# A hybrid decoder block on eight cores: three moves around buffers and loads, and the last LN step of two row tiles split between ScalarE and GpSimd

### What is the reference?

```
def layer_norm(x, g, b):
    mu = mean(x); xc = x - mu
    return xc * rsqrt(mean(xc * xc) + 1e-5) * g + b

x = layer_norm(ALPHA*x + 0.5*swiglu(x, ffn1_w_in, ffn1_w_out), ln1_g, ln1_b)
mix = token_mixer(x, ...)        # gated causal convolution || S5 diagonal state space
x = layer_norm(ALPHA*x + mix, ln2_g, ln2_b)
x = layer_norm(ALPHA*x + 0.5*swiglu(x, ffn2_w_in, ffn2_w_out), ln3_g, ln3_b)
e = (p @ ple_w_in) * sigmoid(x @ ple_w_gate)
x = layer_norm(ALPHA*x + e, ln4_g, ln4_b)
```

### What was edited?

1. Gelu. `rotate_out` of the last quarter (q = 3) takes its temporaries from V[:, 0:4] and V[:, 4:8], which quarters 0 and 1 no longer need but for column 127; the temporaries are columns 0 to 126. The first gelu waits for three rotate_outs, not four.
2. Start. The x_t load of th = 1 comes in two halves too, each with its semaphore. In the units of f = 0 of the first FFN the 16 matmuls go k 0-3 of both h first, then k 4-7 of both h, and the wait for the second half stands before the ninth.
3. x. In the first half SyncE waits for the last FFN unit before it loads row tile 1 and those behind it.
4. End. For m = 1, l = 3, s = 5 and 6, VectorE's last step is gone. ScalarE multiplies the tile in place by the power (`end_scaled`; tile 5 between t7's work and the square of tile 6, tile 6 behind the gate of tile 7), and GpSimd adds the bias in place, in its own order right behind the power of the same tile, and counts `s_y`.

```
@@ SyncE, GpSimd
+                        elif s == 1:
+                            full(sp, ("f", 0, 0, NF - 1, 1))
...
             pool.tensor_tensor(st[:, 5:6], st[:, 3:4], MHALF, ALU.pow).then_inc(s_rstd, 1)
+            if (m, ln, s) in SHARED_ENDS:      # [(1, 3, 5), (1, 3, 6)]
+                pool.wait_ge(s_tr, SHARED_ENDS.index((m, ln, s)) + 1)
+                x = X[:, s, :].rearrange("p (a b) -> p a b", a=16)
+                pool.tensor_tensor(x, x, GB4[1], ALU.add).then_inc(s_y, 1)
...
-        load_xt(0, 1)
+        for h, s_half in enumerate((s_xt[1], s_xt_k[1])):
+            pool.dma_start(out=XT[:, 4 * h:4 * h + 4, 512:1024],
+                           in_=xt_d[0, 1].rearrange("p (k c) -> p k c", k=8)[:, 4 * h:4 * h + 4, :]).then_inc(s_half, 16)
@@ TensorE, ffn_unit
-            for h in range(2):
-                for k in range(8):
-                    if (m, st, f, th, h, k) == (0, 0, 0, 0, 0, 4):
-                        pe.wait_ge(s_xt_k, 16)
+            hk = [(h, k) for h in range(2) for k in range(8)]
+            if (m, st, f) == (0, 0, 0):
+                hk.sort(key=lambda i: i[1] // 4)
+            for h, k in hk:
+                if (m, st, f, h, k) == (0, 0, 0, 0, 4):
+                    pe.wait_ge(s_xt_k[th], 16)
...
@@ ScalarE
+        def end_scaled(m, l, s):
+            n = tile_no(m, l, s)
+            act.wait_ge(s_t, SHARED_ENDS.index((m, l, s)) + 1)
+            act.wait_ge(s_rstd, n + 1)
+            act.activation(out=X[:, s, :], in_=X[:, s, :], func=AF.Identity, scale=LNS[n % 2][:, 5:6]).then_inc(s_tr, 1)
...
                 if q == 0:
-                    act.wait_ge(s_sbf, 4 * m + 4)
+                    act.wait_ge(s_sbf, 4 * m + 3)
...
+                if (m, s) == (1, 7):           # behind gate(1, 7)
+                    end_scaled(1, 3, 6)
             elif kind == "pe" and key[2] != 5:
+                if key[1:] == (1, 6):
+                    end_scaled(1, 3, 5)
                 square(key[1], 3, key[2], None)
@@ VectorE
+            if (m, l, s) in SHARED_ENDS:
+                ins.then_inc(s_t, 1)           # L1077; no ln_out for these tiles
...
-            t0, t1 = TR[0][:, :, :, 0:127], TR[1][:, :, :, 0:127]
+            t0, t1 = [t[:, :, :, 0:127] for t in (TR if q < 3 else (V[:, 0:4], V[:, 4:8]))]
```

More of the change, by code:

```diff
@@ L196, in tile_no @@
     return LN_N[m, ln, s]
+SHARED_ENDS = [(1, 3, 5), (1, 3, 6)]
 def build_program():
@@ L352, in build_program @@
     s_xt = [sem("xt_loaded%d" % i) for i in range(2)]
-    s_xt_k = sem("xt_second_half_loaded")
+    s_xt_k = [sem("xt_second_half_loaded%d" % i) for i in range(2)]
     s_last = sem("last_half_tile_done")
@@ L370, in build_program @@
     s_rstd = sem("rstd_done")
+    s_t = sem("product_for_shared_end")
+    s_tr = sem("shared_end_scaled")
     s_vs = sem("mixer_variance_scaled")
@@ L481, in rstd @@
             pool.tensor_tensor(st[:, 5:6], st[:, 3:4], MHALF, ALU.pow).then_inc(s_rstd, 1)
+            if (m, ln, s) in SHARED_ENDS:
+                pool.wait_ge(s_tr, SHARED_ENDS.index((m, ln, s)) + 1)
+                x = X[:, s, :].rearrange("p (a b) -> p a b", a=16)
+                pool.tensor_tensor(x, x, GB4[1], ALU.add).then_inc(s_y, 1)
         load_f(0, 0, 0, (0,))
-        for h, s_half in enumerate((s_xt[0], s_xt_k)):
+        for h, s_half in enumerate((s_xt[0], s_xt_k[0])):
             pool.dma_start(out=XT[:, 4 * h:4 * h + 4, 0:512],
@@ L594, in ffn_unit @@
             take(key)
-            for h in range(2):
-                for k in range(8):
-                    if (m, st, f, th, h, k) == (0, 0, 0, 0, 0, 4):
-                        pe.wait_ge(s_xt_k, 16)
-                    ins = pe.matmul(bank(key, h), lhsT=w[:, k, 128 * h:128 * h + 128], rhs=XT[:, k, th * 512:(th + 1) * 512],
-                                    start=k == 0, stop=k == 7)
+            hk = [(h, k) for h in range(2) for k in range(8)]
[4 more added lines that the diff above has]
+                    pe.wait_ge(s_xt_k[th], 16)
+                ins = pe.matmul(bank(key, h), lhsT=w[:, k, 128 * h:128 * h + 128], rhs=XT[:, k, th * 512:(th + 1) * 512],
+                                start=k == 0, stop=k == 7)
             ins.then_inc(s_full, 1)
@@ L1076, in ln_sum @@
                 dve.wait_ge(s_gb4, 32 * (m + 1))
-            chain(dve.scalar_tensor_tensor(out=t, in0=x, scalar=st[:, 1:2], in1=gain, op0=ALU.add, op1=ALU.mult))
+            ins = dve.scalar_tensor_tensor(out=t, in0=x, scalar=st[:, 1:2], in1=gain, op0=ALU.add, op1=ALU.mult)
+            if (m, l, s) in SHARED_ENDS:
+                ins.then_inc(s_t, 1)
+            else:
+                chain(ins)
             if l in (0, 2):
@@ L1081, in ln_out @@
         def ln_out(m, l, s):
+            if (m, l, s) in SHARED_ENDS:
+                return
             n = tile_no(m, l, s)
```

### What does the profiler show before the change?

The page is one execution under the profiler, slowest core; times in us unless marked ns, Lnnn a source line. Parts: engine busy times, 40 slices in busy tenths (PEclk is TensorE's granted clock), DMA queues, the critical chain, the costliest instruction groups (busy, mean ns, idle before and its releaser), DMA issues.

```text
span 1444.6 us, 20274 instructions; the slowest of 8 cores (1438.8 to 1444.6 us)
## 1 busy us (share of the span) xinstructions
PE 1403.3 (97%) x7152; PEld 655.7 (45%) x7152; DVE 709.4 (49%) x1162; ACT 419.5 (29%) x606; POOL 157.5 (11%) x230
## 2 busy tenths in 40 slices
PE   5999999999999999999999999999999999999995
PEld 2444444444444444444444444444444444444442
DVE  1688534389568221235752122435866752122577
ACT  2112323431325311124331111334232451111433
POOL 1110000000003011011320100000000221100022
PEclk9999999999999999999999999999999999999998
DMA  9985950324823598371497993012375319763211
GB/s 142 150 139 112 160 146 1 86 47 77 141 61 59 97 164 136 57 103 30 91 173 145 208 172 59 0 59 52 66 122 113 59 33 167 131 123 44 44 56 61
DMA packets 52576, 140.28 MB, mean 97 GB/s; under 512 B 20992, under 2 KB 29184, under 8 KB 47360
## 3 DMA queue, kind: packets, MB, share of 16 engines
q0 software_dynamic: 32768, 106.96, 45.4%
q1 hardware_dynamic: 19712, 32.03, 6.8%
HBM read 235.45 MB, written 10.49 MB: 170 GB/s over the span
## 4 chain that ended last, share of the span: by engine, by line
PE 87%; DVE 8%; DMA 2%; issue 2%; ACT 1%; POOL 0%; DVEq 0%; ACTq 0%; POOLq 0%
PE psall L599 40%; PE psall L612 21%; PE psall L662 4%; PE psall L748 4%; PE psall L784 4%; DVE arena L1023 3%; PE psall L773 2%; PE psall L753 2%; PE psall L761 2%; PE psall L650 2%; DMA arena<-x_t 2%; PE psall L580 1%; PE psall L669 1%; DVE arena L1286 1%; PE psall L796 1%
## 5 line engine op out<-in xcount | busy, mean ns | idle before, releaser
L599 PE MATMUL psall<-arena 128*128 128x512 bf16 x2816 | 614.7, 380 | 18.3 <-DMA arena<-x_t 15.4
L599 PEld LDWEIGHTS psall<-arena 128*128 128x128 bf16 x2816 | 275.0, 98 | 350.8 <-issue 24.8
L1263 DVE TENSOR_TENSOR arena<-arena,psall 128x512 bf16<-128x512 f32 x176 | 120.6, 687 | 384.1 <-ACT arena L886 370.0
L612 PE MATMUL psall<-arena 128*128 128x512 bf16 x1408 | 308.5, 379 | 0.0
L886 ACT ACTIVATE arena<-psall 128x512 f32<-128x512 f32 x176 | 105.2, 598 | 458.5 <-PE psall L599 416.2
L612 PEld LDWEIGHTS psall<-arena 128*128 128x128 bf16 x1408 | 137.1, 98 | 162.3
L840 ACT ACTIVATE arena<-arena 128x1024 bf16<-128x1024 f32 (+1 forms) x64 | 67.6, 1057 | 231.1 <-DVE arena L1047 231.1
L1047 DVE SCALAR_TENSOR_TENSOR arena<-arena,psall 128x1024 f32<-128x1024 f32 x48 | 58.6, 1221 | 135.5 <-PE psall L612 131.5
L1023 DVE TENSOR_TENSOR arena<-arena 128x16 f32<-128x16 f32 (+8 forms) x184 | 97.9, 532 | 20.1 <-ACT arena L881 2.8
L454 POOL DMA_DIRECT2D arena<-ffn_w_in x88 | 47.3, 546 | 465.1 <-PE psall L599 382.0
L1093 DVE SCALAR_TENSOR_TENSOR arena<-arena 128x1024 f32<-128x1024 f32 x64 | 81.7, 1276 | 29.6 <-POOL arena L481 25.9
(11 more groups left out here) (128 smaller groups left out, 969.1 us busy)
## 6 DMA issues: line engine op xcount, KB each, us to landing
arena<-ffn_w_in POOLq DMA_DIRECT2D x88, 512.0 KB, 11.2
arena<-ffn_w_out POOLq DMA_DIRECT2D x8, 1536.0 KB, 21.9
arena<-ffn_w_out POOLq DMA_DIRECT2D x8, 1280.0 KB, 19.4
arena<-x SPq DMA_DIRECT2D x16, 512.0 KB, 18.3
arena<-mix_w_g_ssm POOLq DMA_DIRECT2D x8, 1024.0 KB, 9.9
out<-arena SPq DMA_DIRECT2D x15, 512.0 KB, 2.7
arena<-mix_w_g_conv POOLq DMA_DIRECT2D x8, 768.0 KB, 7.3
arena<-ln_g SPq DMA_DIRECT2D x8, 512.0 KB, 5.5
```

What stands on the lines that cost most here:

```text
L599: ins = pe.matmul(bank(key, h), lhsT=w[:, k, 128 * h:128 * h + 128], rhs=XT[:, k, th * 512:(th + 1) * 512], start=k == 0, stop=k == 7)
L612: ins = pe.matmul(bank(key, h), lhsT=H[:, k, s * 128:(s + 1) * 128], rhs=WOUT[:, k, h * 512:(h + 1) * 512], start=k == 0, stop=k == NF - 1)
L1263: free(dve.tensor_tensor(H[:, f, th * 512:(th + 1) * 512], TMPA[u % 2], bank(key, 1), ALU.mult), key)
```

### How fast was the old version?

| | |
|---|---|
| Median of 3 runs | 1447.52 us (1446.82 to 1447.53) |
| The profiled execution | 1445.62 us |
| Its span, slowest core | 1444.6 us (cores 1438.8 to 1444.6) |
| TensorE | busy 1403.3 us, 97% |
| VectorE, ScalarE, GpSimd | busy 49%, 29%, 11% |
| Chain that ended last | PE 87%, DVE 8%, DMA 2%, issue 2%, ACT 1% |
| Mean granted TensorE clock | 0.993 to 0.996 on the cores |

### What did the forecast say?

TensorE, busy nearly throughout, was taken as the bound, apart from gaps, lower-clock time and the two ends. On core 6, -9.15 - 1.5 + 0 + 2.0 = -8.65 us, so 1447.52 became 1438.9 us; range 1434.8 to 1441.8.

### Did it help?

Faster: a run takes 0.82% less time than it did.

| | before | changed |
|---|---|---|
| Median | 1447.53 us | 1435.3 us |
| Ratio, 95% interval | | 0.9918 (0.9902 to 0.9934) |
| Slowest core of an execution | 1444.6 us (profiled) | 1433.7, 1434.3, 1435.3, 1434.2 us |
| Profiled spans, used cores | 1438.8 to 1444.6 | 1432.2 to 1434.6 |

In some executions one die runs at a lower clock and takes longer; all times here are of executions without that (four of the changed kernel: 1434.76, 1435.26, 1435.37, 1436.34), and of its profiled execution, which had it, I read cores 0 to 3, the other die. A ratio of 0.9918 is 0.0082 x 1447.5 = 11.9 us gained (9.6 to 14.2), or 1435.7 us. The forecast was 8.65 us and 1438.9. The time is faster than the likeliest case by 3.2 us and lies inside the range of 1434.8 to 1441.8.

What follows compares the result with a forecast made beforehand.

Steps and rivals of the forecast that it cites:

- the likeliest case: Whole kernel: the forecast sum, 8.65 us gained on core 6, median 1438.9 us; chance 0.50.
- I take 3.88 for both: Mixers: from y2's last matmuls to the first STM transposes, 3.88 us in both halves once TensorE no longer pauses.
- Rival C: Gelu wait: TensorE's clock still falls, or the fourth rotate_out is the new wait; gain 6.3 us, 1441.7 us; chance 0.13.
- The term of 9.15 us: Gelu wait, core 6: gaps and lost clock removed in both halves, 4.37 + 4.78 = 9.15 us gained.
- at most by TensorE's 1.73: Start: VectorE's train moves earlier at most by TensorE's lead at the second x_t tile, 8 matmuls or 1.73 us.
- VectorE is near its limit: First FFN: VectorE's table steps run almost without pause and limit the start's gain to 1.2 to 1.73, taken as 1.5 us.
- The first unit alone: Start: reordered matmuls of the first unit remove the wait for the second half tile, worth 0.8 to 2.4 us.
- The cost is 2 x (2.6 + 0.45 - 2.03) = 2.0 us lost: End: GpSimd's additions delay VectorE's L1077 of the next tile, twice; 2.0 us lost, 0.3 to 3.8 at the bounds.
- rival B: End: GpSimd's addition starts before the next tile's L1047 and delays it; 4.0 us lost, 1440.9 us; chance 0.10.
- rival A: End: GpSimd's additions hide, VectorE is not held, each L1077 comes 0.6 us sooner; 1435.7 us; chance 0.20.
- P: End: duration of GpSimd's bias addition over 128x1024 f32, taken as 2.6 us between 1.75 and 3.5.
- Rival E: End: GpSimd's addition costs far more; with P from 8.4 us the kernel is slower, say 1451 us; chance 0.02.

Runs made afterwards that it cites:

- the other four kernels with the whole pause: Kernel before with only the x_t halves (1445.1 us), only the later x loads (1446.03), only the new end (1446.26), or only rotate_out's temporaries moved (1446.34).
- The part alone: Kernel before with only the gelu change (fourth rotate_out's temporaries in V, gelu waits for three): 1436.08 us, ratio 0.9930 (0.9911 to 0.9950).
- the first experiments: Experiments timed in one series with the kernel before; among them that kernel with only the start change, 1445.1 us against 1446.4, ratio 0.9991.
- The parts alone: Kernel before with one of the four changes each: gelu 1436.08 us, start 1445.1, x loads 1446.03, end 1446.26.

### Why was the prediction right or wrong?

**Part 1: the mechanism held, the size was at the lower end for the slowest core.** The step "I take 3.88 for both" gave 3.83; the wait of TensorE is gone, the table load stands where y0 ends, the fourth rotate_out is no new wait, and the clock stays up. Rival C is excluded by y on all cores. The term of 9.15 us was core 6 of one execution (4.37 + 4.78). The 80 stretches show that the loss of clock is not the same each time: 0 to 2.8 us on top of the 3.13. On the mean of the cores the gain is 2 x (8.24 - 3.83) = 8.8 us; but the time is that of the slowest core, and there the clock has as a rule fallen more: in the profiled execution before, cores 2, 3 and 4 lost nothing to it (y 6.84 to 7.01) and were the quickest, at 1440.7, 1438.8 and 1439.6 us; cores 1 and 5, with y of 9.74 and 8.25, and 9.64 and 8.53, had 1444.6. Core 6, with the same span, was a mild case: it had 16.9 us of y and a late front (180.26 against a mean of 178.91), while cores 1 and 5 would have given 18.0 - 7.66 = 10.3 and 18.2 - 7.66 = 10.5. In the other four kernels with the whole pause the slowest cores had 16.9, 18.4, 18.2 and 17.9 us of y, which is 9.2 to 10.7 over 7.66. The part alone gave 10.1 by the times, an interval of 7.2 to 12.9 that would hold 9.15 as well; the stretches show that it lay at the lower end of what the slowest cores lose. The kernel without the pause has no such spread: in the four executions listed with the result its cores lie within 1.8 to 3.3 us of each other instead of 5.8.

**Part 2: 1.5 forecast, 1.2 measured.** Six kernels without it have fronts of 178.55 to 179.14 (mean 178.9), six with it 177.54 to 177.92 (mean 177.7). The step "at most by TensorE's 1.73", carried by the second tile, held: its first 8 matmuls are done when the second half lands, and without that tile's halves the front is 178.88. "VectorE is near its limit" held more strongly than it was costed: TensorE waits 1.5 to 2.5 us for L1295 on cores 0 to 5 now, and waited 0.9 to 1.9 for L1263 on the cores before. I hadn't seen that the next unit's weights would be late (1.15 us on core 0); the second tile's landing hides that. The first unit alone, which I gave 0.8 to 2.4 us, gives nothing to the end of the front.

**Part 3: 0 forecast, none measured.**

**Part 4: here a step failed.** It is "The cost is 2 x (2.6 + 0.45 - 2.03) = 2.0 us lost". Measured is 0.22. The order of events was as written: the addition waits for L1073, which began 0.55 us ahead of it (0.35 in my sum, so rival B is out), then L1083 stands still (so rival A is out), and L1103 follows. Three terms were off. P was taken as 2.6, the middle between 1.75 and 3.5, and is 2.2, and what follows it as 0.45 and is 2.47 - 2.2 = 0.27; that is 2 x 0.6. And I missed a term altogether: removing the last step also removes VectorE's wait for its own L1077, which stood in front of the sigmoid product and cost 0.32 us a tile (the product's start at 1428.52 was in the view of the earlier trace rows, 0.24 us of idle before it that end with L1077, and I put no price on it). With them, 2 x (2.2 + 0.27 - 2.03 - 0.32) = 0.2. Rival E needed P over 8.4. ScalarE's scaling took 1.15 (1.23 taken) without a table load, and was hidden. The Trainium skill (GPSIMD Engine Reference, section 3.1), whose 4497 ns for 2048 columns made P 2.25 as an estimate, was nearer than my middle; this trace's 2.2 agrees with it.

The rule of the Trainium skill (SBUF — State Buffer, section "Who interferes with whom"), that the engine which issues first holds the port for its whole instruction, is now borne out from VectorE's side as well: 0.22, 0.77 and 1.85 us for the same L1083.

**The sum.** Of the 3.2 us between forecast and result 1.8 are the tail (2.0 against 0.2) and about 1 is part 1 on the slowest core (10.1 against 9.15); part 2 takes back 0.3. The rest, under 1 us, is within the interval of the ratio and is not explained by a stretch. The kernel before differed by 1.1 us between two series: its median was 1447.52 beside the changed kernel (five executions) and 1446.41 beside the first experiments (eleven). The likeliest case was the one that happened, rival A would have given the same time for another reason, and only the traces tell them apart. The parts alone sum to 10.1 + 1.2 + 0 - 0.2 = 11.1 us, against 11.9 of all together; the difference is again of that size.

### What carries over to other kernels?

Cost a pause of TensorE as a distribution: its length is certain, the clock lost behind it varies from core to core, and the slowest core's time takes the unlucky draw. When a step is moved off an engine, list the waits that go with it, the engine's waits for itself too; here that wait could have been moved alone, and with the step left on VectorE that gave more (tail 25.84) than handing it over (26.58). And before giving GpSimd two-operand work beside a VectorE chain, look for VectorE's next two-operand instruction, however small: here it ended only with GpSimd's.

### What did the runs show of the hardware?

- A VectorE instruction of 128x1 with two SBUF operands took 1.85 us beside a GpSimd addition of 128x1024 f32, 0.77 beside one of 128x512, 0.22 alone.
- The profile's duration of a GpSimd instruction includes its standing still: 2.88 us shown, 2.2 its own.
- A pause of TensorE of 1.86 us was followed by the lower clock in 9 of 16 cases (1.6 us lost), one of 3.13 us in 53 of 80 (up to 2.8 us lost). What decides the single case stays open.
- A VectorE wait for a semaphore of its own previous instruction cost 0.32 us between two large instructions (1.52 against 1.20 from start to start).
